# Seven block products for eight in three of six down blocks of a feed-forward sublayer

**Profiler page.** One profiled execution on the slowest core, in us unless ns is written; L12 is line 12 of the kernel. 1 busy time (PEld: TensorE's weight loads), 2 busy tenths in 40 slices (PEclk: granted clock), 3 DMA queues, 4 the chain that ended last, 5 costly groups with the idle time before them and its releaser, 6 DMA issues.

```text
span 2705.6 us, 36753 instructions
## 1 busy us (share of the span) xinstructions
PE 2659.2 (98%) x14476; PEld 2477.3 (92%) x14476; DVE 1400.8 (52%) x2546; ACT 951.9 (35%) x1580; POOL 1575.1 (58%) x852
## 2 busy tenths in 40 slices
PE   8999999999999999999999999999999999999998
PEld 8899999899879899999899999998899798999998
DVE  5643333679866543333764333337766576433335
ACT  4232332444343232232432322244344342323323
POOL 2576866768443585686536865684211325767665
PEclk9999999999999999999999999999999999999999
DMA  3222221323313121222321221241001222222213
GB/s 134 78 71 65 77 83 58 109 96 99 120 55 115 59 77 55 70 78 78 133 86 63 78 78 55 71 140 68 11 23 32 71 85 72 71 71 77 80 55 125
DMA packets 61946, 211.01 MB, mean 78 GB/s; under 512 B 8016, under 2 KB 11600, under 8 KB 61776
## 3 DMA queue, kind: packets, MB, share of 16 engines
q1 hardware_dynamic: 54384, 185.95, 20.8%
q10 hardware_dynamic: 7392, 22.71, 2.2%
HBM read 193.62 MB, written 12.58 MB: 76 GB/s over the span
## 4 chain that ended last, share of the span: by engine, by line
PE 84%; DVE 11%; issue 2%; ACT 1%; POOL 1%; DMA 1%; ACTq 0%; SPq 0%; DVEq 0%; POOLq 0%
PE ps L1109 27%; PE ps L1111 27%; PE ps L1110 27%; DVE raw_sum L1822 2%; DVE sum L1822 1%; DVE y L1829 1%; DVE x L1840 1%; PE ps L1226 1%; PE ps L1383 1%; DVE y L1846 1%; DVE ps L1962 1%; PE ps L1240 1%; DVE pair L1720 1%; POOL pacc L1096 0%; DVE xn L1893 0%
## 5 line engine op out<-in xcount | busy, mean ns | idle before, releaser
L1056 POOL TENSOR_TENSOR w_lo<-w_stage,w_hi 128x1024 fp32r<-128x1024 f32 (+1 forms) x455 | 1018.6, 2267 | 589.7 <-ACT w_hi L1445 583.6
L1109 PE MATMUL ps<-xn,w_hi 128*128 128x384 f32 x1920 | 644.3, 336 | 2.5 <-issue 1.6
L1110 PE MATMUL ps<-xn,w_hi 128*128 128x384 f32 x1920 | 642.5, 335 | 0.0
L1111 PE MATMUL ps<-xn,w_lo 128*128 128x384 f32 x1920 | 642.1, 334 | 0.0
L1445 ACT ACTIVATE w_hi<-w_stage 128x1024 fp32r<-128x1024 f32 (+1 forms) x455 | 436.4, 983 | 98.1 <-POOL w_stage L1067 54.7
L1109 PE MATMUL ps<-w_hi,hid 128*128 128x512 f32 x1056 | 412.7, 391 | 4.9 <-DVE y L1834 3.4
L1111 PE MATMUL ps<-w_hi,hid 128*128 128x512 f32 x1056 | 411.5, 390 | 0.0
L1110 PE MATMUL ps<-w_lo,hid 128*128 128x512 f32 x1056 | 411.3, 390 | 0.0
L1829 DVE TENSOR_TENSOR y<-y,ps 128x512 f32<-128x512 f32 x276 | 188.4, 686 | 343.6 <-PE ps L1111 343.3
L1109 PEld LDWEIGHTS ps<-xn,w_hi 128*128 128x128 f32 x1920 | 360.8, 188 | 5.8 <-issue 5.1
L1110 PEld LDWEIGHTS ps<-xn,w_hi 128*128 128x128 f32 x1920 | 360.8, 188 | 0.8
(11 more groups left out here) (219 smaller groups left out, 3872.1 us busy)
## 6 DMA issues: line engine op xcount, KB each, us to landing
w_stage<-weights SPq DMA_DIRECT2D x311, 512.0 KB, 3.7
x_kept<-x ACTq DMA_DIRECT2D x18, 512.0 KB, 2.6
x<-x_kept ACTq DMA_DIRECT2D x18, 512.0 KB, 7.6
g_pre<-rows SPq DMA_DIRECT2D x7, 512.0 KB, 5.4
spread_w<-spread_in SPq DMA_DIRECT2D x6, 576.0 KB, 6.5
late_spread_w<-spread_in SPq DMA_DIRECT2D x6, 576.0 KB, 6.5
x<-x_in SPq DMA_DIRECT2D x6, 512.0 KB, 8.1
g_post<-rows SPq DMA_DIRECT2D x6, 512.0 KB, 5.5
```

The source lines that it names most:

```text
L1056: pool.tensor_tensor(w_lo[:, s, 0:n], w_stage[:, s, 0:n], w_hi[:, s, 0:n].bitcast(F32), ALU.subtract).then_inc(w_split, 1)
L1109: pe.matmul(out, a[0], m[0], start=start, stop=False)
L1110: pe.matmul(out, a[0], m[1], start=False, stop=False)
L1111: return pe.matmul(out, a[1], m[0], start=False, stop=stop)
```

**Old kernel.**

- median of three runs: 2707.35 us (2707.15 to 2708.66)
- span of the profiled execution: 2705.6 us
- PE busy: 2659.2 us (98%)
- GpSimd (POOL) busy: 1575.1 us (58%)
- VectorE (DVE) busy: 1400.8 us (52%)
- ScalarE (ACT) busy: 951.9 us (35%)
- granted TensorE clock: 0.9 or more of full speed in all 40 slices
- DMA: 211.01 MB, mean 78 GB/s

**Computes.**

```python
def swiglu(x, w_gate, w_up, w_down):
    return (jax.nn.silu(x @ w_gate) * (x @ w_up)) @ w_down

x = x + FFN_RESIDUAL_WEIGHT * rms_norm(swiglu(rms_norm(x, pre1), wg1, wu1, wd1), post1)
x = x + rms_norm(mixer_fn(rms_norm(x, mix_pre_g), *mixer_params), mix_post_g)
x = x + FFN_RESIDUAL_WEIGHT * rms_norm(swiglu(rms_norm(x, pre2), wg2, wu2, wd2), post2)
```

**Modification.** In the blocks that begin at chunks 6, 10 and 14 the down product is made of seven block products. The hidden activations of such a block form a 2 x 2 matrix of blocks (token half by chunk parity) and the down weights another (chunk parity by column half). The sums S1 to S4 of activations are made by VectorE, the differences T1 to T4 of weights by GpSimd. Each block product covers three token tiles and two chunks. Two groups of four loaded units take the place of the one group of four; seven of the eight are split. S2 and a part of S4 lie in the memory of `g_pre`, A21 in that of `rope`; SyncE loads the gain rows of the norms at the start of the last block, and `rope` later.

```diff
+MIXED = (6, 10, 14)
+FIRST_TURN = (1, 0, 0, 1, 0, 0)
@@ place_units()
+                if c0 in MIXED:
+                    MIX_NO[len(SLOT)] = len(MIX_NO)
+                    AUX.add(len(SLOT) + 3)
+                    turn = group([("mix", b, c0, w) for w in ("B11", "B21", "T2", "B12")], 4, (3, 0, 1, 2))
+                    MIX_NO[len(SLOT)] = len(MIX_NO)
+                    turn = group([("mix", b, c0, w) for w in ("T1", "T3", "B22", "T4")])
+                    continue
@@ the seven products: activations, weights, PSUM banks, starts a sum, token tile, column half
+MIXES = (("A11", "B11", (0, 1, 2), True, 0, 0), ("A12", "B21", (4, 5, 4), True, 0, 0),
+         ("S2", "T2", (0, 1, 2), False, 0, 1), ("S1", "T1", (3, 6, 7), True, 3, 1),
+         ("S3", "T3", (0, 1, 2), False, 3, 1), ("S4", "B22", (3, 6, 7), False, 0, 1),
+         ("A22", "T4", (0, 1, 2), False, 3, 0))
@@ plan()
+    def mixes(b, n):
+        c0 = FFN_BLOCKS[n][0]
+        for i, (_, w, *_) in enumerate(MIXES):
+            u = UNIT["mix", b, c0, w]
+            for t in range(3):
+                d = len(s.d)
+                s.d[b, n, i, t] = d
+                s.weights(until=u)
+                s.add(1.37, "mix", b, n, i, t, d)
+                if t == 2:
+                    s.free(u, "out", d + 1)
+                s.weights()
+            if i < 2:
+                s.add(0, "late_sum", b, n, i)
@@ memory
+        mix_at = {"A11": spot["hid"], "A12": spot["hid"] + mix_bytes, "A22": spot["hid"] + 2 * mix_bytes,
+                  "S1": spot["hid"] + 3 * mix_bytes, "S2": spot["g_pre"]}
+        raw_a21 = over("raw_a21", [P, 2, HALF], spot["rope"])
+        raw_s4 = [over("raw_s4", [P, HALF], spot["g_pre"] + mix_bytes), r_sum]
@@ SyncE
             for u in [i for i in range(RING, UNITS) if LOADED[i]]:
                 for b, kind in enumerate(SUBS):
-                    middle = UNIT0[b] + (KV_UNIT[1] if kind == "mla" else 9)
                     if kind == "conv":
                         continue
-                    if u == middle and b > 0:
-                        sp.wait_ge(y_gain, TILES * b)
+                    middle = UNIT0[b] + KV_UNIT[1] if kind == "mla" else UNIT["pair", b, FFN_BLOCKS[-1][0], 0, 0]
+                    if u == middle:
+                        if kind == "ffn":
+                            sp.wait_ge(y_done, work.d[b, len(FFN_BLOCKS) - 2, len(MIXES) - 1, 2] + 1)
+                        if b > 0:
+                            sp.wait_ge(y_gain, TILES * b)
                         row(g_post[:, :], POST_ROW + b, post_loaded)
                     if u == middle and kind != "mla" and b + 1 < len(SUBS):
                         sp.wait_ge(xn_ready, TILES * (b + 1))
                         row(g_pre[:, :], PRE_ROW + b + 1, pre_loaded)
...
                 wait_free(sp, u)
...
                 load(u)
@@ GpSimd
+            def mix_sums(u):
+                n, slots = 3 * MIX_NO[u], [w_stage[:, SLOT[u + i], :] for i in range(4)]
+                for i in range(4):
+                    pool.wait_ge(w_loaded[SLOT[u + i]], 16 * LOADS[u + i])
+                if u + 3 in AUX:
+                    b11, _, b22, b12 = slots
+                    pool.tensor_tensor(b12, b12, b11, ALU.subtract).then_inc(mix_w, 1)
+                    pool.wait_ge(mix_w, n + 1)
+                    pool.tensor_tensor(b22, b22, b12, ALU.subtract).then_inc(mix_w, 1)
+                else:
+                    b11, b12, b22, b21 = slots
+                    pool.tensor_tensor(b11, b12, b11, ALU.subtract).then_inc(mix_w, 1)
+                    pool.tensor_tensor(b12, b22, b12, ALU.subtract).then_inc(mix_w, 1)
+                    pool.tensor_tensor(b21, b21, b22, ALU.subtract).then_inc(mix_w, 1)
+                    pool.wait_ge(mix_w, n + 2)
+                    pool.tensor_tensor(b21, b21, b11, ALU.add).then_inc(mix_w, 1)
@@ PE
+            def mix_product(b, n, i, t, d):
...
+                for e in range(2):
+                    mm = mm3(ps[:, banks[t], :], [mix[a][:, j, e, toks(t)] for j in range(2)], unit(u, e * WIDE, WIDE),
+                             first and e == 0, e == 1, chained=i != 1)
+                mm.then_inc(out_full, 1)
@@ VectorE: sums of activations, and the 21 additions to y
+            def mix_sum(b, c):
...
+                dve.tensor_tensor(s1, a21, a22, ALU.add).then_inc(mix_raw, 1)
+                dve.wait_ge(mix_raw, raw + 1)
+                dve.tensor_tensor(s2, s1, a11, ALU.subtract).then_inc(mix_raw, 1)
+                dve.tensor_tensor(a21, a11, a21, ALU.subtract).then_inc(mix_raw, 1)
+                dve.wait_ge(mix_raw, raw + 2)
+                dve.tensor_tensor(raw_s4[e][:, :], a12, s2, ALU.subtract).then_inc(mix_raw, 1)
...
+            def mix_out(b, n, i, t, d):
+                _, _, banks, _, row, h = MIXES[i]
+                dst = y[:, row + t, half_row(h)]
+                dve.wait_ge(out_full, d + 1)
...
+                dve.tensor_tensor(dst, dst, ps[:, banks[t], :], ALU.add).then_inc(y_done, 1)
```

More of the change, by code:

```diff
@@ L113, in place_units @@
         UNIT0.append(len(SLOT))
-        free, turn = [list(range(4)), list(range(4, 8))], 0
+        free, turn = [list(range(4)), list(range(4, 8))], FIRST_TURN[b]
         def group(names, loaded=4, after=(0, 1, 2, 3)):
@@ L149 @@
 for _u in range(UNITS):
-    TASKS += ([("sums", _u)] if _u in SUM_NO else []) + [("split", _u)]
+    TASKS += ([("sums", _u)] if _u in SUM_NO else [("mix_sums", _u)] if _u in MIX_NO else [])
+    TASKS += [("split", _u)] if _u not in AUX else []
+SPLITS = [sum(_i not in AUX for _i in range(_u + 1)) for _u in range(UNITS)]
 def blocks(b):
@@ L227, in __init__ @@
         self.d = {}
-        self.pairs = {}
+        self.mix = {}
+        self.pairs, self.lows = {}, [0]
         self.lat, self.lat_turn = {}, {}
@@ L258, in weights @@
             if until is None:
-                first = max([i for i in SUM_NO if i <= u], default=-9)
-                need = range(u, u + 4) if kind == "sums" else (() if u < first + 4 else (u,))
+                first = max([i for i in (*SUM_NO, *MIX_NO) if i <= u], default=-9)
+                need = range(u, u + 4) if kind in ("sums", "mix_sums") else (() if u < first + 4 else (u,))
                 if any(before(i) is not None and (before(i) not in self.free_at or self.clock < self.free_at[before(i)]
@@ L265, in weights @@
             self.add(0.0, kind, u)
+            if kind == "mix_sums" and u + 3 in AUX:
+                self.free(u + 3, "mix", 3 * MIX_NO[u] + 2)
             self.task += 1
@@ L268, in weights, with block_start, mixed, mix_no @@
                 break
+def block_start(c):
+    return max(s for s, _ in FFN_BLOCKS if s <= c)
+def mixed(c):
+    return block_start(c) in MIXED
+def mix_no(b, c):
+    return MIX_NO[UNIT["mix", b, block_start(c), "B11"]] // 2
 def before(u):
@@ L313, in products @@
         s.pairs[b, c, g] = m
+        if g == 1:
+            s.lows.append(s.lows[-1] + (3 if mixed(c) else 4))
         for i in range(7):
@@ L510, in plan @@
                         products(b, c, g)
-                if n < len(FFN_BLOCKS) - 1:
+                    if mixed(c):
+                        s.add(0, "mix_sum", b, c)
+                if mixed(c0):
+                    mixes(b, n)
+                elif n < len(FFN_BLOCKS) - 1:
                     for h in range(2):
@@ L693, in trunk @@
         assert room >= block_bytes + 3 * HALF * 4, room
+        mix_bytes = 2 * 2 * HALF * 4
+        mix_at = {"A11": spot["hid"], "A12": spot["hid"] + mix_bytes, "A22": spot["hid"] + 2 * mix_bytes,
+                  "S1": spot["hid"] + 3 * mix_bytes, "S2": spot["g_pre"]}
+        mix = {n: over(f"mix_{n}", [P, 2, 2, HALF], at, F32R) for n, at in mix_at.items()}
+        raw_mix = {n: over(f"raw_mix_{n}", [P, 2, 2, HALF], at) for n, at in mix_at.items()}
+        mix["S3"], mix["S4"] = mix["A11"], mix["A12"]
+        raw_a21 = over("raw_a21", [P, 2, HALF], spot["rope"])
+        raw_s4 = [over("raw_s4", [P, HALF], spot["g_pre"] + mix_bytes), r_sum]
         y_gained = over("y_gained", [P, D_MODEL], spot["xn"])
@@ L750, in trunk @@
         sum_step, sum_hi, w_sum, spilled = (sem(n) for n in ("sum_step", "sum_hi", "w_sum", "spilled"))
+        mix_w, mix_raw, mix_hi, mix_lo = (sem(n) for n in ("mix_w", "mix_raw", "mix_hi", "mix_lo"))
         pads, taps_full, tap_done, product_done, pool_added, conv_done = (sem(n) for n in (
@@ L818, in sum_group, with mix_group, mix_sums_done @@
             return next((i for i in range(u - 3, u + 1) if i in SUM_NO), None)
+        def mix_group(u):
+            return next((i for i in range(u - 3, u + 1) if i in MIX_NO), None)
+        def mix_sums_done(u):
+            return 3 * MIX_NO[u] + 2 if u + 3 in AUX else 3 * (MIX_NO[u] - 1) + 6
         def unit_columns(u):
@@ L841, in wait_free @@
                 engine.wait_ge(proj_full, n)
+            elif what == "mix":
+                engine.wait_ge(mix_w, n)
             else:
@@ L978, in _ @@
```

(133 more changed lines are left out.)

33 lines of the change are left out of this document (19 added, 14 removed).

**After the run.** The kernel now needs 11.9% more time.

| | before | after |
|---|---|---|
| median | 2707.57 us (2707.15 to 2708.66) | 3031.36 us (3028.75 to 3033.17) |
| ratio | | 1.1191, 95% interval 1.1175 to 1.1207 |
| span of the profiled execution | 2705.6 us | 3026.9 us |

The account below looks back on a forecast made before the run. The prediction took PE as the limit where the change acts. From 2707 us it took 49 for dropped matmuls, added 48 for stalls and 88 for SyncE's held-back weights: 2794, stated as 2792 us, range 2755 to 2818.

Parts of the forecast that it names:

- The real cost is SyncE's: Before the last block's first pair weights, SyncE waits and issues gain rows first; PE stands about 22 us per sublayer, 88 us.
- the 211 GB/s that I took as a peak: Rate for two gain rows and two weight loads at the last block, 512 KB each, landing after about 12 us.
- the 2.7 us for the third unit's low half: At the last block, the third unit's split by GpSimd comes 2.7 us too late, part of PE's 22 us.
- That stall of 3.3 us: In each mixed block, T1 is ready after about 15.5 us, while the first three down products fill 12.3.
- about 1 us at the next pair group: In each mixed block, PE's further stall after the one of 3.3 us; together they take the saving back.
- the twelve blocks bring about nothing: In the mixed blocks, 49 us saved by dropped matmuls is offset by 48 us of stalls.
- GpSimd's load: Per mixed block, three more splits and six full-width differences add 22 us, 85 of the 87 left.
- the 4.3 of the forecast: PE's stalls per mixed block: 3.3 us waiting for T1 and about 1 us at the next pair group.
- Seven products for eight drop 18 of the 144: In each mixed block, 18 matmuls of 512 columns fewer save 4.1 us, 49 us over twelve blocks.

**Why the prediction was wrong.**

**The direction was right, the size was not, and the largest cause was not in the sum.** I forecast 2792 us, range 2755 to 2818; it took 3031 us. The forecast had put all of the loss on late weights at the last block of each sublayer (88 us) and nothing on the twelve mixed blocks. They took 20 us more each, some 240 us.

**The main cause of the measured outcome: VectorE stood behind GpSimd.** The change has VectorE make sums of activations from two SBUF inputs while GpSimd works on the weights almost without a break. A 128 x 384 sum takes 0.55 us if GpSimd is not in an instruction and 2.6 to 2.8 us if it is in one over 1024 columns. With one input of the same sums read from PSUM the kernel took 2863.9 us in place of 3031.4: 167.5 us of the loss of 324. With GpSimd's instructions cut to a quarter of their length the sums fell to 1.0 to 1.1 us. PE's lost time per mixed block was 12.4 us at the additions to `y`, 3.3 us in the first pair of chunks, 2.4 us at the low half of A11, and 6.0 us of slower matmuls, for the granted clock falls in a wait (0.63 on average over the 12 us of the long one, between the levels of 1.2 and 2.4 GHz, where the block before had 1.00) and stays low a few us behind it. Less the 4.1 us of the dropped matmuls, that is the 20 us.

The Trainium skill, "SBUF — State Buffer", section "Who interferes with whom", states that a VectorE instruction with two SBUF inputs contends with a GpSimd instruction that reads SBUF, and that one with at most one SBUF input, outside the 2-port modes, does not. The Trainium skill, "SBUF — State Buffer", section "Summary: rules for kernel authors", states that of the two the second to issue "fully blocks" until the first is done. The traces agree: 2.6 to 2.8 us against 0.55 us by the place of one input, and about 1.1 us when the GpSimd instruction in the way was a quarter as long.

**"The real cost is SyncE's: about 22 us in each of four sublayers, 88 us."** The mechanism was right: SyncE's wait for the last mixed product and the two gain rows hold back the weights of the last block. The size was a sixth too large. PE stood 17 us and not 22, and moving the gain rows behind the first pair's weights brought 75.2 us, 19 per sublayer with the lower clock behind the hole. Two terms were too long. The weights landed 9 us after the last product and not 12: the transfers ran at 357 GB/s on average from 505 to 513 us, and the 211 GB/s that I took as a peak is a mean over 6.8 us in a stretch where the loads came one by one. And of the 2.7 us for the third unit's low half, PE waited 0.4.

**"That stall of 3.3 us, and about 1 us at the next pair group, take the saving back."** This was the step that failed: that late weights are all that a mixed block has to pay, so that "the twelve blocks bring about nothing". It followed the weights alone and put the new work of VectorE, the sums and the additions to `y` behind them, at nothing, without a reason. A mixed block took 111 us, not the 91 of the sum, and VectorE's sums, held up by GpSimd, are what PE waited for. GpSimd's load was forecast well (22 us more per block; 87.4 us against 63.3, 24 more), but PE waited for GpSimd's low halves only 5.1 us in the whole kernel, as the wait for VectorE covered them. With the sums read from PSUM they cost 29 to 35 us, 2.4 to 2.9 per block, against the 4.3 of the forecast.

**"Seven products for eight drop 18 of the 144: 49 us."** Right as a count: 216 matmuls fewer. It was gained in no run. With one input of the sums read from PSUM, the gain rows loaded later and most of GpSimd's differences left out, the kernel still took 2745.6 us, 38 us above the kernel before. A mixed block then takes 93.1 us for 86.9 us of matmuls. 4.8 us of it are five waits: 3.0 us for low halves of weights, 1.5 of them for B11's, and 1.8 us for the additions to `y`. Twelve blocks at 2.1 us over the 91.0 of before are 25 of the 38 us. About 11 of the remaining 13 us lie in the last block's down product of three sublayers, 3.7 us each: PE waits 3.0 us there, behind two 128 x 2 instructions of VectorE that take 2.3 us each and not 0.16 while GpSimd makes two low halves. That is the same effect again, read from the trace and not tested by a run.

**The order of the losses.** Of 324 us, the place of one input of the sums accounts for 167.5 us and the late weights of the last block for 75.2 us, 240.0 us together. GpSimd's differences account for 45.8 us more, partly again through VectorE's lows of S2 and S1 that still read SBUF twice: with the differences left out, PE's wait for `y` fell from 52.1 to 21.4 us. The last 38 us are, but for about 2, the waits just named.

**What could have been read beforehand.** The kernel before has the same effect in its sums of blocks: the same 128 x 1536 instruction takes 1.75 us in one place and 3.84 in another.

```profile
L1822 DVE TENSOR_TENSOR raw_sum<-xn x16: 1748/1748/1761, 51.5 to 2233.3; 128x1536 f32<-128x1536 f32 x16
...
L1822 DVE TENSOR_TENSOR raw_sum<-sum,xn x8: 3841/3846/3857, 81.0 to 2247.8; 128x1536 f32<-128x1536 f32 x8
```

These are the shortest, median and longest duration in ns. GpSimd's timeline of the kernel before tells the two places apart (start us, us, instruction, and the idle time before it):

```profile
76.97 6.28 POOL L1056 TENSOR_TENSOR w_lo<-w_stage,w_hi 128x1024 fp32r<-128x1024 f32 x2 [31.74 <-ACT w_hi L1445]
84.76 2.38 POOL L1056 TENSOR_TENSOR w_lo<-w_stage,w_hi 128x1024 fp32r<-128x1024 f32 x1 [1.50 <-ACT w_hi L1445]
```

In the 31.74 us in which GpSimd is idle the first form takes 1.75 us (51.53, 60.40); the two of the second form, at 81.0 and 84.9, begin while GpSimd makes a low half. The forecast used none of these rows.

**What to carry to other kernels.**

Before work is added to VectorE, look at how many of its tensor inputs lie in SBUF and what GpSimd does at that time: price an instruction with two SBUF inputs at the length of GpSimd's instruction, not at its own, and keep one input in PSUM where it already lies there. Busy time that grows more than the work is waiting time counted as work: VectorE went from 57 to 78 instructions per block and from 32 to 63 us busy, and the same 78 took 47.7 us with one input of the sums in PSUM and most of GpSimd's differences left out. A wait put into a queue that also carries prefetches, such as SyncE's, holds back all that stands behind it, so put it behind the loads that PE needs first.

**What the runs showed of the hardware that I had not expected.**

- VectorE, 128 x 384 in float32 with two SBUF inputs: 0.55 us alone, 2.6 to 2.8 us against a GpSimd instruction over 1024 columns, 1.5 to 1.7 us against one over 512 (the sums of a block's first pair, 205.68 to 210.4 us in the kernel after), and 1.0 to 1.1 us against one over 256. The waiting time is counted as busy. GpSimd was slowed only a little: 2.7 us for a low half or difference against 2.4 us.
- Six transfers of 512 KB (two gain rows and four units of weights) issued within 3.5 us reached 437 GB/s in slices of 0.4 us (the view goes from 500 to 515 us, the first of them is issued at 503.96):

```profile
GB/s 0 0 0 0 0 0 0 0 0 0 0 0 0 218 371 229 229 251 295 295 415 415 317 328 339 382 382 426 415 426 393 437 426 415 426 317 186 66 11 0
```

- The same arithmetic cut in four made GpSimd's pieces of 256 columns 0.78 us apart on average (16 in 12.56 us), against 2.4 to 2.7 us for 1024 columns: 3.1 us in all for the same work.
- After the 17 us hole the matmuls of 384 columns went 0.32 us apart for about 4 us (520.6 to 524.1), and then 0.17 us apart as before the hole; the granted clock over the 27 us from the hole's start was 0.68.
